# The running sums of a state-space layer spread by broadcast DMA and a GpSimd mask, in place of choosing products on TensorE

## The chip, the cores and the metric

The kernel runs on the 8 cores of one Trainium2 chip. Each core works on half of one of 4 sequences; no core speaks to another. The time is that of one execution on the device, in microseconds (us), of the slowest core.

## What is computed

One layer of a hybrid encoder over rows of 1024 values: an RMS norm, one wide projection, then retention on one part of its columns and a Mamba-2 scan (SSD) on the other, the sum of both through an output projection, and a feed-forward block. The part that matters here is the SSD scan:

```
a_cs = cumsum(dt * a)                         # per head, along the rows of a chunk
seg  = a_cs[l] - a_cs[s]
lmat = exp(where(causal, seg, -inf))
cb   = einsum('bclgn,bcsgn->bclsg', cm, bm)   # 4 groups, 4 heads each
y_diag = einsum(..., cb * lmat, xdt)
y_off  = einsum(cm, h_prev) * exp(a_cs)
y = (y_diag + y_off + xs * d_skip) * silu(z)  # then an RMS norm in 4 groups
```

Where row s of a chunk stands on the partitions and row l on the free axis, `lmat` for one head is a 128x128 tile exp(a_cs[l] - a_cs[s] + log dt[s]). The part that depends on s is one number for each partition and goes into ScalarE's bias. The part that depends on l is the same in every partition: each head's running sum has to be spread over all 128 partitions. That spreading is what the change is about.

## The kernel before

The work goes in tiles of 128 rows. A core runs NF = 32 full tiles (its own rows) and NP = 33 before them, of which it wants only the states. The program has four stages, one after the other: retention over all 65 tiles (to about 815 us of the profile), the SSD's projections and states of the earlier tiles (to about 1108 us), the SSD of the 32 full tiles (to about 1858 us), and the feed-forward block. Every engine has its own list of instructions, written out in a fixed order in Python (`pe`, `act`, `dve`, `pool`, `sp`); semaphores are the only thing that ties the lists to each other. No scheduler moves anything. So an instruction that waits holds up all that stands behind it on its engine.

The third stage is the one that is touched. For a full tile `j` the lists are:

- **TensorE**: `select(j, 0)` and `select(j, 1)`, `cb(j)`, one block of the next pair's projection (`sproj`), the output projection `outp(j - 2, 0)`, `select(j, 2)` and `select(j, 3)`, `outp(j - 2, 1)`, `ydiag` and `yoff` of both halves, and then, for the next pair of tiles, three more `sproj` with their convolutions (`conv`), `fstates(j)` and the gate's projection `zproj(j + 1)`. The projections of a pair are shared out over its two tiles, `b0` to `b0 + 3` in each.
- **ScalarE** (`act`): `spread(j, 0)`, `spread(j, 1)` (four exponentials of 128x128 each, after a table load), `take` (evicts a projection), `y_norm(j - 1, 0)`, `spread(j, 2)`, `spread(j, 3)`, `y_norm(j - 1, 1)`, then `take`, `silu`, `y_sq(j)` and `gate_silu(j + 1)`.
- **VectorE** (`dve`): `mask(j)`, `mt(j, 0)` to `mt(j, 3)` (they multiply the exponentials by `cb`), `residual`, `weigh_x`, `y_off` and `y_add` of both halves, then `tap`, `state` and `to_bf` for what comes next.
- **GpSimd** (`pool`): `decay(j)`, `halo`, `gate(j, 0)`, `gate(j, 1)`, `rs4(j)`.
- **SyncE** (`sp`) issues the transfers, transposes (`turn_ys`, `turn_xB`, `load_yr`) and plain ones (`load_pair`, `load_res`, `store_h`).

Before the stage, `f_step` takes the running sums of all full tiles (products with the triangle `U` in `piece`), splits each into three bfloat16 parts, and one DMA transpose turns them to `aT`. `select(j, g)` multiplies `aT` by a constant `sel` that is 1 in the rows of one head: TensorE so copies that head's sum to all partitions, in PSUM banks 5 and 6, and adds -30000 to blocks of 8 columns that lie before the row. What remains above the diagonal is taken out by `mask`, which multiplies `cb` by a triangle, and by `mt`, which caps the exponential at `BIG`.

## Time and profile before

| | |
|---|---|
| median of 3 runs | 2795.06 us (2791.22 to 3245.87) |
| the profiled execution | 2794.01 us |
| its span, slowest core (core 6) | 2792.3 us |
| spans of the eight cores | 2775.0 to 2792.3 us |
| mean granted TensorE clock | 0.989 to 0.992 |
| TensorE, ScalarE, VectorE, GpSimd busy | 97%, 48%, 44%, 35% of the span |
| the third stage, 1108 to 1858 us | 32 tiles |

The span runs from the first to the last instruction; the execution's own time is 1.7 us more. Times in the rows below are from the span's start, of core 6. TensorE's matmuls overlap, so its busy time shows where it has work, not how fast this goes; a start time is firmer than an end.

### The profile page before, as it was taken

The page shows a single profiled execution, that of the slowest core. Times are in us where ns is not written, and L with a number is a line of the kernel's source. Part 1 is how long each engine was busy: PE and PEld are TensorE (multiplying, and loading weights), DVE is VectorE, ACT ScalarE, POOL GpSimd, SP SyncE. Part 2 cuts the span into 40 slices and gives each one's busy share as a digit, 9 for nine tenths or more (in the row PEclk, how much of TensorE's full clock was granted, in tenths as well). Part 3 has the DMA queues.
Part 4 walks back from the last instruction along what each step waited for, and adds up shares of the span by engine and source line. Part 5 has one row for each costly group of instructions (what it writes and reads, how often), then busy time and mean ns, then how long its engine had stood idle before and what let it go on. Part 6 is the DMA issues. An engine that isn't in the chain of part 4 may idle for free.

```text
span 2792.3 us, 66442 instructions; the slowest of 8 cores (2775.0 to 2792.3 us)
## 1 busy us (share of the span) xinstructions
PE 2697.6 (97%) x23628; PEld 1799.8 (64%) x23628; DVE 1221.5 (44%) x2277; ACT 1338.9 (48%) x3060; POOL 983.3 (35%) x1358
## 2 busy tenths in 40 slices
PE   5999999999989999999999999979999999999998
PEld 2445455555558887666666666646767677777775
DVE  2335667777765555555555555531111111111111
ACT  2555544454445555777777777742323222222221
POOL 3544555555531111222222222243333333333332
PEclk9999999999999999999999999989999999999999
DMA  9886777555436546577774444394111111111110
GB/s 168 186 180 161 151 153 148 134 125 130 112 78 117 92 96 122 95 141 137 148 133 115 91 99 95 100 224 132 47 50 47 50 47 50 47 50 47 51 47 35
DMA packets 417633, 295.26 MB, mean 106 GB/s; under 512 B 348960, under 2 KB 357408, under 8 KB 416800
## 3 DMA queue, kind: packets, MB, share of 16 engines
q1 hardware_dynamic: 400832, 238.54, 36.5%
q0 software_dynamic: 16480, 52.47, 11.1%
q8 instruction: 198, 3.24, 0.5%
q14 instruction: 123, 1.01, 0.1%
HBM read 183.10 MB, written 75.76 MB: 93 GB/s over the span
## 4 chain that ended last, share of the span: by engine, by line
PE 92%; DMA 3%; DVE 1%; ACT 1%; issue 1%; POOL 1%; SPq 0%; POOLq 0%; DVEq 0%; ACTq 0%
PE ps L754 23%; PE ps L1160 16%; PE ps L1141 15%; PE ps L893 13%; PE ps L1008 8%; PE ps L918 5%; PE ps L930 4%; PE ps L975 1%; DMA arena<-arena 1%; DMA arena<-w_scr 1%; DMA arena<-xin 1%; PE ps L807 1%; DMA arena<-hnT_scr 1%; PE ps L790 1%; PE ps L792 1%
## 5 line engine op out<-in xcount | busy, mean ns | idle before, releaser
L754 PE MATMUL ps<-arena 128*128 128x512 bf16 x3104 | 694.1, 382 | 37.8 <-DMA arena<-arena 28.1
L754 PEld LDWEIGHTS ps<-arena 128*128 128x128 bf16 x3104 | 299.6, 98 | 386.2 <-issue 48.3
L1141 PEld LDWEIGHTS ps<-arena 128*128 128x128 bf16 x8192 | 461.6, 98 | 8.6 <-issue 1.3
L720 POOL TENSOR_TENSOR arena<-arena 128x512 bf16<-128x512 bf16 x256 | 278.4, 1088 | 532.0 <-ACT arena L1432 532.0
L1141 PE MATMUL ps<-arena 128*128 128x128 bf16 x8192 | 464.1, 219 | 1.0 <-DVE arena L1793 1.0
L1160 PE MATMUL ps<-arena 128*128 128x512 bf16 x2048 | 447.2, 379 | 2.2 <-DMA arena<-w_scr 2.2
L893 PE MATMUL ps<-arena 128*128 128x256 bf16 (+1 forms) x3712 | 442.8, 273 | 5.4 <-DMA arena<-hnT_scr 5.2
L1432 ACT ACTIVATE arena<-ps 128x512 bf16<-128x512 f32 x256 | 151.9, 594 | 611.0 <-PE ps L1141 528.2
L893 PEld LDWEIGHTS ps<-arena 128*128 128x128 bf16 x3712 | 360.6, 99 | 50.0 <-issue 6.6
L1160 PEld LDWEIGHTS ps<-arena 128*128 128x128 bf16 x2048 | 199.0, 98 | 236.8 <-issue 2.7
L1718 DVE SCALAR_TENSOR_TENSOR ps<-arena,ps 128x256 f32<-128x256 bf16 (+1 forms) x464 | 202.4, 482 | 235.3 <-PE ps L918 234.3
L1316 ACT ACTIVATE arena<-ps,arena 128x256 bf16<-128x256 f32 (+1 forms) x464 | 192.7, 466 | 184.7 <-DVE ps L1718 184.6
L559 POOL TENSOR_TENSOR arena<-arena 128x512 bf16<-128x512 f32 x194 | 246.9, 1275 | 84.6 <-DVE arena L1483 80.7
L1008 PE MATMUL ps<-arena 128*128 128x512 bf16 x1024 | 236.5, 385 | 12.1 <-DMA arena<-arena 12.1
L1201 ACT ACTIVATE arena<-ps,arena 128x128 bf16<-128x128 f32 x520 | 148.7, 374 | 156.1 <-PE ps L754 156.1
L1482 DVE TENSOR_TENSOR arena<-ps,arena 128x512 f32<-128x512 f32 x194 | 133.5, 688 | 195.6 <-PE ps L754 178.5
L918 PE MATMUL ps<-arena 128*128 128x256 bf16 (+1 forms) x1392 | 189.7, 272 | 11.4 <-ACT arena L1292 5.5
L1292 ACT ACTIVATE arena<-ps 128x512 bf16<-128x512 f32 (+1 forms) x232 | 138.6, 598 | 109.9 <-PE ps L893 104.3
L625 POOL TENSOR_TENSOR arena<-arena 128x512 f32<-128x512 f32 x64 | 73.9, 1156 | 323.1 <-DVE arena L1770 323.1
L1869 DVE SCALAR_TENSOR_TENSOR arena<-arena 128x1024 f32<-128x1024 f32 x32 | 60.2, 1883 | 287.5 <-POOL arena L712 287.5
L1008 PEld LDWEIGHTS ps<-arena 128*128 128x128 bf16 x1024 | 98.6, 99 | 126.6 <-issue 19.4
L918 PEld LDWEIGHTS ps<-arena 128*128 128x128 bf16 x1392 | 132.5, 98 | 43.1 <-issue 20.1
(156 smaller groups left out, 2841.1 us busy)
## 6 DMA issues: line engine op xcount, KB each, us to landing
arena<-xin SPq DMA_DIRECT2D x97, 512.0 KB, 4.3
hnT_scr<-arena SPq DMA_DIRECT2D x65, 256.0 KB, 2.9
arena<-hnT_scr SPq DMA_DIRECT2D x65, 256.0 KB, 4.7
w_scr<-w_ff POOLq DMA_DIRECT2D x16, 1024.0 KB, 12.7
hmid_scr<-arena SPq DMA_DIRECT2D x32, 512.0 KB, 3.1
arena<-hmid_scr SPq DMA_DIRECT2D x32, 512.0 KB, 3.6
out<-arena SPq DMA_DIRECT2D x32, 512.0 KB, 2.9
arena<-w_in POOLq DMA_DIRECT2D x56, 256.0 KB, 5.9
```

Source lines behind the costliest of these rows:

```text
L559: e.tensor_tensor(out=dst, in0=tA[c % 2], in1=tB[c % 2], op=ALU.add).then_inc(S["r_add"], 1)
L720: e.tensor_tensor(out=flat(uT[(U + j) % 2][:, 4 * g:4 * g + 4, :]), in0=relu[n % 2], in1=relu[n % 2], op=ALU.mult).then_inc(S["c_u"], 1)
L754: m = e.matmul(bank(c % 3), lhsT=hnT[i % 3][:, kc, :], rhs=wR[:, kc, c0:c0 + 512], start=(kc == 0), stop=(kc == 7))
L893: m = e.matmul(o, lhsT=wx[:, kc, c0:c0 + T], rhs=rhs, start=(kc == 0), stop=(kc == 7), skip_group_check=True)
L918: m = e.matmul(bank(VBANK[n])[:, k * 256 + off:k * 256 + 256], lhsT=diag[:, blk * 3 + w, :], rhs=xcb[:, blk, w + off:w + 256], start=(w == ...
L1008: m = e.matmul(bank((4, 7)[h]), lhsT=lhs, rhs=wO[:, kc, h * 512:(h + 1) * 512], start=(kc == 0), stop=(kc == 15))
L1141: m = e.matmul(bank((0, 1, 6)[n % 3])[:, k * T:(k + 1) * T], lhsT=w1g[g][:, kc, k * T:(k + 1) * T], rhs=h2T[j % 2][:, kc, :], start=(kc == ...
L1160: m = e.matmul(bank((3, 5)[h]), lhsT=uT[(U + j) % 2][:, fc, :], rhs=w2f[fc][:, h * 512:(h + 1) * 512], start=(fc == 0), stop=(fc == 31))
L1201: m = e.activation(out=v[i % 2][:, hd * DK:(hd + 1) * DK], in_=bank(c % 3)[:, k * T:(k + 1) * T], func=AF.Copy, scale=sc)
L1316: e.activation(out=o, in_=src, func=AF.Silu, bias=C("cb")[:, blk:blk + 1]).then_inc(S["s_silu"], 1)
L1432: e.activation(out=relu[n % 2], in_=bank((0, 1, 6)[n % 3]), func=AF.Relu).then_inc(S["c_relu"], 1)
L1718: m = e.scalar_tensor_tensor(out=o, in0=xcb[:, blk, 3 + off:259], scalar=C("cw")[:, blk * 4 + 3:blk * 4 + 4], in1=o, op0=ALU.mult, op1=ALU ...
```

## The change

`select`, its constant `sel` and the three-part split are gone. `piece` makes each full tile's running sums a second time, turned (heads on partitions), in f32; `f_step` copies them to `aTs`, and SyncE writes them to a scratch `aT_scr` in HBM. From there `load_sums(j)` reads, for each of the four groups `g`, the sums of four heads (512 f32 values, 2 KB) into all 128 partitions of a buffer `ab[g]`: 256 KB written for each group, 1 MB for each tile. On GpSimd `keep(j)` adds -1e30 before the diagonal (one 128x512 addition for each group). `spread` reads `ab[g]` from SBUF in place of PSUM. As the mask is now in the sums, `mask(j)` is a plain copy and `mt` a plain product. The waits that `select` had go to `yoff`.

SyncE's list for tile `j` now begins with `load_pair(u + 2)` (in every second tile) and `load_sums(j + 1)`; the load of group `g` waits for `s_LT`, the end of `spread(j, g)`. All other transfers of the tile stand behind that. GpSimd runs `keep(j + 1)` between `gate(j, 1)` and `rs4(j)`.

```diff
@@ piece, TensorE, once for each 8 full tiles @@
+                if n >= NPP:
...
+                    e.matmul(bank(7)[0:w, 0:T], lhsT=src[:, c0 * 16:c1 * 16], rhs=C("U"), start=True, stop=True, skip_group_check=True)
@@ f_step, VectorE @@
+                    e.tensor_copy(out=aTs[0:w, k - 2, :], in_=bank(7)[0:w, 0:T]).then_inc(S["b_aT"], 1)
...
-                    e.tensor_copy(out=splits[:, :, 32:48], in_=by16(to)).then_inc(S["b_v"], 1)
@@ SyncE @@
+            def load_sums(j):
...
+                for g in range(4):
+                    if j > 0:
+                        e.wait_ge(S["s_LT"], 4 * (j - 1) + g + 1)
+                    src = aT_d[j * 16 + 4 * g:j * 16 + 4 * g + 4, :].rearrange("h t -> (h t)").unsqueeze(0).to_broadcast([T, 4 * T])
+                    e.dma_start(out=flat(ab[g]), in_=src).then_inc(S[f"s_ab{g}"], 16)
@@ SyncE, tile j @@
+                if t == 1 and u + 2 < U:
+                    load_pair(u + 2)
+                if j < NF - 1:
+                    load_sums(j + 1)
                 load_yr(j)
...
-                if t == 1 and u + 2 < U:
-                    load_pair(u + 2)
@@ GpSimd @@
+            def keep(j):
+
+                for g in range(4):
+                    e.wait_ge(S[f"s_ab{g}"], 16 * (j + 1))
+                    e.tensor_tensor(out=ab[g], in0=ab[g], in1=later.unsqueeze(1).to_broadcast([T, 4, T]), op=ALU.add).then_inc(S["s_am"], 1)
...
                 if j < NF - 1:
+                    keep(j + 1)
                     rs4(j)
@@ TensorE, tile j @@
-                select(j, 0)
-                select(j, 1)
                 cb(j)
...
-                select(j, 2)
-                select(j, 3)
@@ ScalarE, spread @@
-                    m = e.activation(out=LT[:, h, :], in_=bank(5 + g % 2)[:, k * T:(k + 1) * T], func=AF.Exp,
+                    m = e.activation(out=LT[:, h, :], in_=ab[g][:, k, :], func=AF.Exp,
@@ VectorE, mask and mt @@
-                e.tensor_tensor(out=cbm, in0=bank(3).rearrange("p (g n) -> p g n", g=4), in1=tri.unsqueeze(1).to_broadcast([T, 4, T]),
-                                op=ALU.mult).then_inc(S["s_mask"], 1)
+                e.tensor_copy(out=cbm, in_=bank(3).rearrange("p (g n) -> p g n", g=4)).then_inc(S["s_mask"], 1)
...
-                e.scalar_tensor_tensor(out=lt, in0=lt, scalar=BIG, in1=cbm[:, g, :].unsqueeze(1).to_broadcast([T, 4, T]),
-                                       op0=ALU.min, op1=ALU.mult).then_inc(S["s_MT"], 1)
+                e.tensor_tensor(out=lt, in0=lt, in1=cbm[:, g, :].unsqueeze(1).to_broadcast([T, 4, T]), op=ALU.mult).then_inc(S["s_MT"], 1)
```

TensorE's list at the start of a full tile in the middle of the third stage, before: L930 is `zproj` of this tile's gate, L975 `select`, L988 `cb`, L893 `sproj`, L1008 `outp`, L1028 the first product of `ydiag`.

```order
L930 MATMUL ps<-arena 128x512 x8
L975 MATMUL ps<-arena 128x128 x8
L988 MATMUL ps<-arena 128x128 x4
L893 MATMUL ps<-arena 128x256 x16
L1008 MATMUL ps<-arena 128x512 x16
L975 MATMUL ps<-arena 128x128 x8
L1008 MATMUL ps<-arena 128x512 x16
L1028 MATMUL ps<-arena 128x128
```

The same place now: L943 is `zproj`, L978 `cb`, L906 `sproj`, L998 `outp`, L1018 `ydiag`.

```order
L943 MATMUL ps<-arena 128x512 x8
L978 MATMUL ps<-arena 128x128 x4
L906 MATMUL ps<-arena 128x256 x16
L998 MATMUL ps<-arena 128x512 x32
L1018 MATMUL ps<-arena 128x128
```

Both groups of eight small products are gone, and the two halves of the output projection follow each other with nothing between them.

SyncE's list over two full tiles, before: L367 is `load_pair`, L419 `turn_xB`, L430 `load_yr`, L440 `turn_ys`, L434 `store_h`, L424 `load_res`.

```order
L430 DMA_TRANSPOSE arena<-yr_scr 128x8x128
L440 DMA_TRANSPOSE arena<-arena 128x8x128
L434 DMA hmid_scr<-arena 128x1024
L424 DMA arena<-xin 128x1024
L367 DMA arena<-hnT_scr 128x1024 x2
L419 DMA_TRANSPOSE arena<-arena 128x12x128 x2
L430 DMA_TRANSPOSE arena<-yr_scr 128x8x128
L440 DMA_TRANSPOSE arena<-arena 128x8x128
L434 DMA hmid_scr<-arena 128x1024
L424 DMA arena<-xin 128x1024
```

SyncE now: L356 is `load_pair`, L463 `load_sums`, L419 `load_yr`, L429 `turn_ys`, L423 `store_h`, L413 `load_res`, L408 `turn_xB`.

```order
L356 DMA arena<-hnT_scr 128x1024 x2
L463 DMA arena<-aT_scr 128x512 x4
L419 DMA_TRANSPOSE arena<-yr_scr 128x8x128
L429 DMA_TRANSPOSE arena<-arena 128x8x128
L423 DMA hmid_scr<-arena 128x1024
L413 DMA arena<-xin 128x1024
L408 DMA_TRANSPOSE arena<-arena 128x12x128 x2
L463 DMA arena<-aT_scr 128x512 x4
L419 DMA_TRANSPOSE arena<-yr_scr 128x8x128
L429 DMA_TRANSPOSE arena<-arena 128x8x128
```

The pair's two loads now stand at the tile's head, and four loads of sums are ahead of `load_yr` and `turn_ys` in every tile.

GpSimd's list in one full tile, before (L617 `decay`, L610 `halo`, L625 `gate`, L631 and L633 `rs4`):

```order
L617 TENSOR_TENSOR arena<-arena 128x512 x2
L610 COPY arena<-arena 128x2x3 x4
L625 TENSOR_TENSOR arena<-arena 128x512 x2
L631 TENSOR_SCALAR arena<-arena 128x4
L633 TENSOR_TENSOR arena<-arena 128x4
```

And now (L616 `decay`, L609 `halo`, L624 `gate`, L630 `keep`, L636 and L638 `rs4`):

```order
L616 TENSOR_TENSOR arena<-arena 128x512 x2
L609 COPY arena<-arena 128x2x3 x4
L624 TENSOR_TENSOR arena<-arena 128x512 x2
L630 TENSOR_TENSOR arena<-arena 128x512 x4
L636 TENSOR_SCALAR arena<-arena 128x4
L638 TENSOR_TENSOR arena<-arena 128x4
```

Four additions of 128x512 stand between the gate and `rs4`.

## Rows read from the trace of the kernel before

**Rows 1.** The page, part 1: busy time and share of each engine, instructions.

```profile
PE 2697.6 (97%) x23628; PEld 1799.8 (64%) x23628; DVE 1221.5 (44%) x2277; ACT 1338.9 (48%) x3060; POOL 983.3 (35%) x1358
```

**Rows 2.** Windows: tiles 2 to 29; busy us by engine, clock, DMA share, GB/s.

```profile
1154.70:1818.00 663.30, 659.43 (x5265) 444.35 (x5264) 385.42 (x644) 479.31 (x1261) 178.93 (x296) 1.00 0.59 119
```

**Rows 3.** Timeline of TensorE, one tile: start us, duration, line, shape, count.

```profile
1413.79 1.89 PE L930 MATMUL ps<-arena 128*128 128x512 bf16 x8
1415.61 0.62 PE L975 MATMUL ps<-arena 64*128 64x128 bf16 x8
...
1421.69 0.62 PE L975 MATMUL ps<-arena 64*128 64x128 bf16 x8
1422.24 3.63 PE L1008 MATMUL ps<-arena 128*128 128x512 bf16 x16
...
1429.09 0.82 PE L918 MATMUL ps<-arena 128*128 128x256 bf16 x6
```

**Rows 4.** Timeline of ScalarE, the same tile; in brackets the idle time before.

```profile
1416.45 1.28 ACT L1334 ACT_TABLE_LOAD   x1
1417.74 2.17 ACT L1334 ACTIVATE arena<-ps,arena 128x128 bf16<-128x128 f32 x8
...
1420.23 0.96 ACT L1354 ACTIVATE arena<-arena 128x256 bf16<-128x256 f32 x2
1422.19 2.17 ACT L1334 ACTIVATE arena<-ps,arena 128x128 bf16<-128x128 f32 x8 [1.00 <-PE ps L975]
```

**Rows 5.** Timeline of VectorE, the same tile.

```profile
1424.53 0.69 DVE L1747 SCALAR_TENSOR_TENSOR arena<-arena 128x512 bf16<-128x512 bf16 x1 [0.34 <-ACT arena L1334]
1425.14 1.22 DVE L1733 TENSOR_TENSOR arena<-arena 128x1024 bf16<-128x1024 bf16 x1
...
1428.27 0.68 DVE L1762 TENSOR_TENSOR arena<-ps,arena 128x512 f32<-128x512 f32 x1
```

**Rows 6.** Source L1334 (`spread`): what its engine sat idle for, us, times.

```profile
  PE ps L975: 38.7, 30
```

**Rows 7.** Lines L1354 (`y_norm`) and L1316 (`silu`): ns, min/median/max.

```profile
L1354 ACT ACTIVATE arena<-arena x128: 492/557/626, 1135.9 to 1869.0; 128x256 bf16<-128x256 f32 x128
L1316 ACT ACTIVATE arena<-ps,arena x464: 359/467/494, 816.8 to 1817.8; 128x256 bf16<-128x256 f32 x151, 128x128 bf16<-128x128 f32 x4
```

**Rows 8.** Timeline of ScalarE: `y_norm` of the last tile, four in a row.

```profile
1867.81 1.70 ACT L1354 ACTIVATE arena<-arena 128x256 bf16<-128x256 f32 x4 [1.84 <-POOL arena L633]
```

**Rows 9.** Timeline of GpSimd, the tile of rows 3.

```profile
1429.95 1.16 POOL L625 TENSOR_TENSOR arena<-arena 128x512 f32<-128x512 f32 x1 [0.24 <-DVE arena L1770]
1437.67 0.19 POOL L631 TENSOR_SCALAR arena<-arena 128x4 f32<-128x4 f32 x1 [6.57 <-ACT arena L1345]
1438.01 1.03 POOL L633 TENSOR_TENSOR arena<-arena 128x4 f32<-128x4 f32 x1
```

**Rows 10.** Timeline of SyncE's queue, the tile of rows 3.

```profile
1425.28 2.07 SPq L440 DMA_TRANSPOSE arena<-arena  x1
1431.21 0.79 SPq L367 DMA_DIRECT2D arena<-hnT_scr  x2
```

**Rows 11.** DMA issues: KB each, median us from issue to landing.

```profile
arena<-hnT_scr SPq DMA_DIRECT2D x65, 256.0 KB, 4.7
```

**Rows 12.** Timelines at the stage's end, tiles 30 and 31.

```profile
1820.60 3.60 POOL L644 DMA_DIRECT2D arena<-w_scr  x4 [0.74 <-DMA arena<-arena]
1826.35 2.17 ACT L1334 ACTIVATE arena<-ps,arena 128x128 bf16<-128x128 f32 x8 [3.25 <-PE ps L975]
1829.44 1.74 SPq L440 DMA_TRANSPOSE arena<-arena  x1
1842.83 6.04 PE L1008 MATMUL ps<-arena 128*128 128x512 bf16 x16 [6.04 <-DMA arena<-arena]
1849.29 2.17 ACT L1334 ACTIVATE arena<-ps,arena 128x128 bf16<-128x128 f32 x8 [5.61 <-PE ps L975]
```

**Rows 13.** Source L816 (`piece`, f32): ns, min/median/max.

```profile
L816 PE MATMUL ps<-arena x18: 179/275/275, 354.2 to 904.8; 128*128 128x128 f32 x16, 128*128 128x16 f32 x2
```

107 lines of the change are left out of this document (41 added, 66 removed).

## The prediction

> **What bounds the kernel now.** The page comes first [rows 1]: TensorE has work in 97% of the span, the others in less than half. That makes it the first suspect, but a share is an average, and the change lies in one stage. So the second view is the windows of tiles 2 to 29 [rows 2]: 663.3 us for 28 tiles, 23.69 us each, TensorE busy in 99% of it at full clock, ScalarE in 72%, VectorE in 58%, GpSimd in 27%. What the reader should see in it is how little TensorE idles. What one can't see there is whether it sets the pace alone.
>
> For that the timelines of one tile are laid beside each other. On TensorE [rows 3] a tile goes from one `select` to the next, 23.6 us later. There is one stall: the first convolution starts at 1429.09. On VectorE [rows 5] `y_off(j, 1)`, which frees the PSUM bank for that convolution, starts at 1428.27 and takes 0.68, so it ends at 1428.95. The convolution starts as soon as that is known. Backwards from there VectorE is busy without a real gap: `weigh_x` at 1425.14, before it the last `mt` at 1424.53, which waited for ScalarE's last exponential. ScalarE [rows 4] runs without a gap from the table load at 1416.45 to the end of `y_norm` at 1421.19, then waits 1.00 us for TensorE's second `select`, and does eight exponentials. The table load follows on `gate_silu`, which follows on TensorE's `zproj` of the tile before.
>
> So there are two loops of almost the same length. One is TensorE's own work. The other goes zproj, ScalarE, VectorE's last `mt` to `y_off`, the first convolution, and by TensorE back to zproj; it has 1.00 us of slack, the wait for `select`. Over the stage this wait is 38.7 us in 30 tiles [rows 6], of which 3.25 and 5.61 belong to tiles 30 and 31 [rows 12], which leaves 29.8 us for tiles 2 to 29, or 1.07 each.
>
> **Part one: the choosing products.** From the start of a group of eight to the next work TensorE takes 0.55 us (1421.69 to 1422.24) [rows 3]. Some is lost before it too: 16 products of 512 columns last 3.63 us and 8 last 1.89, so one step is 0.22 and eight are 1.74, but from 1413.79 to the group's start at 1415.61 it is 1.82. Two groups: 1.1 to 1.3 us a tile off TensorE's own loop. If that loop alone set the pace, 28 tiles would give 36 us. But the second loop loses only its wait, 1.07 us: 29.8 us in all. TensorE will then stand longer at the first convolution, by the difference of 0.2 us and by whatever the second loop gets in addition.
>
> **Part two: the exponentials read SBUF.** This lies on the second loop, all 16 of a tile. No row has an exponential from SBUF, so it is bounded. `y_norm` reads 256 f32 from SBUF with a scale for each partition, `silu` reads 256 from PSUM with a bias for each: 557 against 467 ns in the median [rows 7]. Upper bound: the whole 90 ns for each of 16, 1.44 us a tile. Lower bound: nothing, since in a chain only the step from one to the next counts. Four `y_norm` in a row take 1.70 [rows 8] and two take 0.96 [rows 4]; three steps and one length against one step and one length gives 0.37 for a step, and PSUM's exponentials of half the width take 2.17/8 = 0.27 each [rows 4]; the other half would add 0.11, as `silu`'s short form (359 ns, its minimum) stands to its long one (467) [rows 7]. 0.38 and 0.37 are the same step. I take the lower end for the steps and add the longer length once at the end of each group of eight, 0.1 to 0.12 us: 0.25 us a tile. The row of the steps is nearer to this case than that of single lengths, because the exponentials stand in rows of eight.
>
> A rule speaks against this. The Trainium skill (VectorE: DVE Perf Modes, section on the TRN2 errata) gives ScalarE 224 cycles of fixed cost from SBUF against 172 from PSUM and says that it is exposed between instructions. 52 cycles at its 1.2 GHz are 43 ns, 0.69 us for sixteen, and by it an estimate of the stage's gain would be (1.07 - 0.69) x 28 = 11 us. No row here shows an exponential in either way; the steps of rows 4 and 8 speak for less.
>
> **Part three: mask and product on VectorE.** `mt` becomes a plain product of the same 512 values. As a scalar_tensor_tensor it takes 0.69 [rows 5]; half of the 1024-wide product `weigh_x` is 0.61. Only the last `mt` of a tile is on the loop: 0 to 0.08 us, taken as 0. `mask` comes before the tile's first exponential is done; nothing.
>
> **Part four: GpSimd.** `keep` is four products of the size of `gate`, which takes 1.16 [rows 9]: 4.6 us. Between the end of the gate and `rs4` GpSimd sits idle for 6.57 us, waiting for ScalarE's squares [rows 9]. The work fits, with 1.9 us to spare, and nobody waits for `rs4` until `y_norm`: it ends at 1439.04, and the next `y_norm` stands at 1420.23 + 23.6 = 1443.8 [rows 4], 4.8 us later. Cost nothing; without that cover each us over 6.6 would first use up those 4.8. The masked sums are ready at 1435.8, and ScalarE asks for them at 1417.74 + 23.6 = 1441.3.
>
> **Part five: SyncE and the transfers.** The four loads stand ahead of `load_yr` and `turn_ys`, and each waits for `spread(j, g)`. `turn_ys(j - 1)` could not start before `y_norm` at 1425.28 anyway [rows 10]; behind it now stand the issue of a fourth load and of `load_yr`, some 2 us. What it brings is used only in the next tile, after 1439, so that is hidden. The pair's load moves from 1431.21 [rows 10] to the tile's start; its reader starts after 1439 in both cases: nothing. A load of sums has the size of a pair's half, 256 KB in rows of 2 KB, which lands 4.7 us after its issue [rows 11]. Issued at 1420 to 1425 and wanted at 1431, it has room. The DMA share of 0.59 [rows 2] grows with 1 MB a tile.
>
> At the stage's end there is no room. GpSimd asks for four pieces of `w1`, 4 MB, at 1820.60; `turn_ys(29)`, issued at 1829.44, lands only when TensorE at last starts `outp(29)` at 1842.83 [rows 12]. That is 13.4 us for a transfer that is wanted at once. Now 1 MB of sums for tile 31 and `load_yr` come ahead of it, into the same crowd. 4 MB took from 1820.6 to 1842.8, or 0.18 MB a us, so one more MB costs about 5.5 us, less what lands in gaps: 0 to 9, I take 5. `keep(31)` is hidden behind the same wait.
>
> **Small parts.** Four more f32 products in `piece` at 0.28 [rows 13]: 1 us. Tiles 0 and 1 have no slack on ScalarE and pay 0.25 each. The splitting and its transpose lay beside other work: nothing. The last `select` of tile 31 saves 0.5.
>
> **The sum.** 28 x (1.07 - 0.25) = 23 us less, 5 + 1 + 0.5 - 0.5 = 6 more: 17 us less than the profiled execution's 2794.0, so 2777. That execution lies 1 us under the median of the runs shown, 2795.06, which leaves 2777 to 2778.
>
> **The rivals.** (a) TensorE alone sets the pace, since the second loop shrinks with it (SBUF costs nothing, the shorter `mt` gives 0.08, waits inside it were slack): 1.3 x 28 = 36 less, 3 more: 2760. For it: 99% busy. Against it: the convolution's start to within 0.15 us of `y_off`'s end. (b) The longer read from SBUF is paid at each exponential. Half of the upper bound is 0.72 a tile: 10 us less and 7 more, 2791; the whole is 1.44, 10 us more on the stage and 2811. The skill's rule above is this rival. Against it are the steps of 0.37. (c) The other side: the loads of sums are slow. 128 partitions all fetch the same 2 KB, which no transfer of the kernel before does. They come one behind the other, with the transposes in the same queue. The first may leave at about 1418.9, when half of the eight exponentials from 1417.74 are done. `keep`'s last step stands at 1431.1 + 3.5 = 1434.6 and may slip by GpSimd's 1.9 and `rs4`'s 4.8 us, to 1441.3. So four in a row may take 22.4 us, 5.6 each. From there each us per load costs 4 us a tile, some 120 us over the stage: at 6 us a load 2777 + 48 = 2825, at 7 us 2945. Against it: 4.7 us for a load of the same size, most of it waiting and overlapped with its neighbours. (d) The products saved are not saved: TensorE waits elsewhere for the same time (at `ydiag` for `mt`) and the stage stays at 23.7 us: 2800.
>
> **How the numbers follow.** The forecast's case has 0.45, (a) 0.15, (b) 0.22, (c) 0.08, (d) 0.10. Forecast and (a) and most of (b) lie in 2757 to 2803; (c) and the end of (b) lie above, and with the last fifth left out the range is 2757 to 2803. 2%, about what a measurement of this kernel can tell from no change, is 56 us: faster by that would need more than all of TensorE's saving (0.01), slower comes from (c) and from transfers that collide in ways not listed (0.07), the rest is within (0.92).
>
> **What would show it.** In the changed kernel the idle time of `spread` for another engine should be gone, the period of tiles 2 to 29 should be 22.9 us (22.4 under (a), 23.3 or more under (b), 23.7 under (d)), TensorE's stall before the first convolution should grow by some 0.5 us, and two groups of eight exponentials should take 2.2 to 2.3 us each (2.5 and more under (b)). `rs4` should still wait for the squares and not for `keep`; a load of sums should land in about 5 us; `outp(29)` should start later against its tile by about 5 us. The forecast is wrong if GpSimd's additions run much slower beside VectorE than `gate` does, or if a broadcast load has a price that no row shows.

## The result and the profile after

| | before | after |
|---|---|---|
| median | 2794.31 us of 8 | 2818.73 us of 8 |
| undisturbed executions | | five, 2798.0 to 2820.2, median 2806.6 |
| ratio after/before | | 1.0064 [1.0046, 1.0082] |
| profiled execution | 2794.01 us | 2817.27 us |
| its spans, cores 0 to 7 | 2775.0 to 2792.3 | 2774.6 to 2815.6 |

The change made the kernel slower by 0.64%, 18 us by the ratio. In some executions of any kernel here the cores of one die run at a lower clock and take longer; "undisturbed" are the others, and every ratio, and every median below this table, is taken over them alone. The time is that of the slowest core, and the profiled execution's cores already tell half of the story:

```profile
core 0: 2815.6 us, clock 0.984
core 1: 2780.2 us, clock 0.989
core 2: 2774.6 us, clock 0.991
core 3: 2786.1 us, clock 0.988
```

The median core of an execution went from 2783 to 2787 us, but the slowest core now stands 18 us from the middle of its execution instead of 6 (medians, before over the 71 executions of the kernel before in all rounds). It is not always the same core: in three of the five executions it is core 0, in the others core 2 and core 6. The page still shows little of it; answering to [rows 1], its line of busy times is

```profile
PE 2667.7 (95%) x23124; PEld 1779.2 (63%) x23124; DVE 1230.5 (44%) x2275; ACT 1355.3 (48%) x3060; POOL 1132.9 (40%) x1486
```

TensorE's 30 us less are the choosing products, GpSimd's 150 more are the masks. To find the loss, the start of `cb` is read from TensorE's timeline, tile by tile (us from one to the next, after, profiled execution):

```
core 0: 21.9 24.5 22.3 23.8 28.1 23.8 22.3 34.0 27.2 23.8 26.1 23.8 27.2 23.8 26.2 23.8 | 22.3 23.8 22.3 23.8 ... 13.3
core 2: 21.6 24.5 22.3 23.8 26.2 23.8 22.3 23.8 22.2 23.8 23.8 23.8 22.3 23.8 25.2 23.8 | 22.3 23.8 22.3 23.8 ... 13.3
core 5: 22.5 24.8 22.3 23.8 22.3 23.8 37.3 23.8 22.3 29.1 25.5 23.8 22.3 23.8 22.3 23.8 | 22.3 23.8 22.3 23.8 ... 13.3
```

Before, nearly every tile takes 23.7 and the last step 17.6. After, a clean pair takes 22.3 + 23.8, 23.05 a tile, and the last step 13.3. From tile 0 to tile 31 a clean loop takes 705 us against 726.5: 21 us won, 17 of them up to tile 30 and 4 in the last step. But all cores have long tiles of 25 to 37 us, 21 of them on the eight cores, and all of them lie in the first 16. Those are the tiles in which GpSimd issues `issue_to`'s conversions of the feed-forward weights, 2 MB read and 1 MB written at the start of each. The median core's loop takes 722 us, 17 more than a clean one. Windows of core 0 up to and from 1500 us, columns as in [rows 2]; after:

```profile
1155.00:1500.00 345.00, 311.68 (x2312) 208.20 (x2310) 187.89 (x309) 239.77 (x616) 151.37 (x205) 0.96 0.88 169
1500.00:1818.00 318.00, 307.54 (x2387) 209.36 (x2386) 197.05 (x320) 241.47 (x618) 148.97 (x192) 1.00 0.59 145
```

and the same windows of before:

```profile
1155.00:1500.00 345.00, 342.92 (x2743) 230.53 (x2742) 199.97 (x333) 249.81 (x657) 96.06 (x161) 1.00 0.64 137
1500.00:1818.00 318.00, 316.27 (x2525) 213.94 (x2523) 185.45 (x312) 229.23 (x604) 82.63 (x135) 1.00 0.41 98
```

The DMA share (last column but one) of the first window rose from 0.64 to 0.88, and the granted clock in it fell from 1.00 to 0.96 (0.97 to 1.00 on the other cores), which doesn't happen in the second window, where the long waits are missing. The 0.59 of [rows 2] was a mean over both windows.

What a long tile is made of: SyncE's queue around tile 7 of core 0 (`cb` at 1281.50, the next at 1315.50); a duration is that of the issue itself:

```profile
1255.75 5.32 SPq L408 DMA_TRANSPOSE arena<-arena  x2
1262.02 23.04 SPq L463 DMA_DIRECT2D arena<-aT_scr  x4
1285.21 1.24 SPq L419 DMA_TRANSPOSE arena<-yr_scr  x1
1286.60 2.96 SPq L429 DMA_TRANSPOSE arena<-arena  x1
```

L463 are the loads of sums, four issues that together take 1.3 us where nothing hinders them (0.32 each). Here they hold SyncE for 23 us, 22 of which are the issues themselves (0.32, 10.29, 7.97 and 3.43). Behind them stand `load_yr` (L419) and `turn_ys` (L429), whose input, the last result of `y_norm`, was ready at 1267.5, 19 us before. GpSimd (L532 is the conversion issued just ahead, L630 `keep`) and TensorE in the same tile:

```profile
1258.36 0.62 POOL L532 DMA_DIRECT2D w_scr<-w_ff  x1
...
1286.04 3.19 POOL L630 TENSOR_TENSOR arena<-arena 128x512 f32<-128x512 f32 x3 [12.55 <-DMA arena<-aT_scr]
```

```profile
1292.35 9.34 PE L998 MATMUL ps<-arena 128*128 128x512 bf16 x32 [8.72 <-DMA arena<-arena]
```

So one stretch of stuck issues delays `keep`, the exponentials (5.18 us) and y's transpose, for which the output product L998 then waits 8.72. The wait is not the whole price. The same 32 products in a clean tile, and the granted clock (last column but two) of the 10 us behind the wait:

```profile
1587.84 7.07 PE L998 MATMUL ps<-arena 128*128 128x512 bf16 x32
```

```profile
1292.00:1302.00 10.00, 9.65 (x45) 4.12 (x46) 3.52 (x6) 6.00 (x15) 4.22 (x8) 0.75 0.80 166
```

After it idled for 8.72 us TensorE ran these products in 9.34 us instead of 7.07, with a mean granted clock of 0.75, between the level of 1.2 GHz (0.50) and that of 2.4 (1.00); in the next 10 us it is back at 1.00. More often it is the transposes of x and B that are stuck, and `ydiag` (L1018) waits. TensorE's waits of core 0, tiles 2 to 29 (us, times, longest):

```profile
PE ps L1018 <- DMA arena<-arena: 14.9, 5, 3.5
PE ps L931 <- DVE arena L1748: 11.6, 13, 1.0
PE ps L998 <- DMA arena<-arena: 8.7, 1, 8.7
PE ps L978 <- ACT arena L1309: 8.3, 14, 0.6
```

The second and fourth are in every other clean tile; the first convolution waits 0.9 us for `y_off`, and `cb`, no longer covered by the first `select`, 0.55 us for `silu`. Before the change the same view has one line, 0.5 us at the convolution.

The stage's end, answering to [rows 12], core 0:

```profile
1847.65 6.46 SPq L419 DMA_TRANSPOSE arena<-yr_scr  x1
1854.32 1.86 SPq L445 DMA_DIRECT2D arena<-hmid_scr  x1
1856.33 6.75 SPq L429 DMA_TRANSPOSE arena<-arena  x1
```

```profile
1868.97 9.45 PE L998 MATMUL ps<-arena 128*128 128x512 bf16 x32 [15.14 <-DMA arena<-arena]
```

`turn_ys(29)` is issued 2.9 us after tile 31's `cb` and its issue takes 6.75 instead of 1.74. The wait of L998 for it is 11.8 to 15.1 us on the eight cores, 12.7 in the median, and was 5.1 (L1008). From `cb(31)` to the end of the program the eight cores need 951.9 us in the median, 945.8 before: 6 more. But 4 of these 6 are only moved. Before, `cb(31)` stood behind a `select` that itself waited (core 6):

```profile
1835.24 1.01 PE L975 MATMUL ps<-arena 64*128 64x128 bf16 x8 [3.00 <-DVE arena L1776]
```

Without that `select`, `cb(31)` comes 13.3 us after `cb(30)` instead of 17.6, and what is behind it waits for y's transpose instead. From `cb(30)` to the end of the program it is 965.3 us against 963.4: the end costs 2 us more, not 6.

### The profile page after: what moved, and what is told of

It reads as the page before. It is cut to its first block, busy times and chain, and to the rows that moved or that the text cites. A ratio compares the mean times of both kernels' runs of the same rounds, so it can differ in the third digit from the quotient of the medians.

```text
span 2815.6 us, 65783 instructions; the slowest of 8 cores (2774.6 to 2815.6 us)
## 1 busy us (share of the span) xinstructions
PE 2667.7 (95%) x23124; PEld 1779.2 (63%) x23124; DVE 1230.5 (44%) x2275; ACT 1355.3 (48%) x3060; POOL 1132.9 (40%) x1486
## 4 chain that ended last, share of the span: by engine, by line
PE 79%; DMA 6%; SPq 4%; ACT 4%; issue 3%; DVE 2%; POOL 1%; ACTq 0%; DVEq 0%; POOLq 0%
PE ps L761 23%; PE ps L1153 16%; PE ps L1134 15%; PE ps L906 10%; PE ps L998 5%; PE ps L931 4%; DMA arena<-arena 3%; SPq L463 2%; ACT arena L1309 1%; PE ps L943 1%; DMA hmid_scr<-arena 1%; ACT arena L1338 1%; DMA arena<-hnT_scr 1%; SPq L429 1%; DMA arena<-w_scr 1%
## 5 line engine op out<-in xcount | busy, mean ns | idle before, releaser
L906 PE MATMUL ps<-arena 128*128 128x256 bf16 (+1 forms) x3712 | 450.0, 276 | 7.9 <-DMA arena<-hnT_scr 7.8
L906 PEld LDWEIGHTS ps<-arena 128*128 128x128 bf16 x3712 | 364.7, 100 | 56.3 <-issue 9.2
L998 PE MATMUL ps<-arena 128*128 128x512 bf16 x1024 | 232.8, 386 | 29.5 <-DMA arena<-arena 29.5
L931 PE MATMUL ps<-arena 128*128 128x256 bf16 (+1 forms) x1392 | 190.8, 273 | 19.2 <-DVE arena L1748 12.4
L624 POOL TENSOR_TENSOR arena<-arena 128x512 f32<-128x512 f32 x64 | 74.0, 1157 | 323.3 <-DVE arena L1756 323.3
L998 PEld LDWEIGHTS ps<-arena 128*128 128x128 bf16 x1024 | 101.4, 99 | 149.2 <-issue 39.1
## 6 DMA issues: line engine op xcount, KB each, us to landing
w_scr<-w_ff POOLq DMA_DIRECT2D x16, 1024.0 KB, 11.1
```

The lines of the kernel that those rows point to most:

```text
L906: m = e.matmul(o, lhsT=wx[:, kc, c0:c0 + T], rhs=rhs, start=(kc == 0), stop=(kc == 7), skip_group_check=True)
L931: m = e.matmul(bank(VBANK[n])[:, k * 256 + off:k * 256 + 256], lhsT=diag[:, blk * 3 + w, :], rhs=xcb[:, blk, w + off:w + 256], start=(w == ...
L998: m = e.matmul(bank((4, 7)[h]), lhsT=lhs, rhs=wO[:, kc, h * 512:(h + 1) * 512], start=(kc == 0), stop=(kc == 15))
```

## The experiments

Theories. **1**: the long tiles come from the traffic, the sums' 1 MB a tile beside the conversions. **2**: SyncE's new order. **3**: the broadcast, 128 partitions that fetch one row.

**Conversions out of the way, the order undone, distinct rows.** First, GpSimd's conversions in the stage before:

```
                     if u >= 1 and b == 1:
                         load_wO(u)
+                issue_to(40 + u)
...
-                if j < NF // 2:
-                    issue_to(40 + 16 * (j + 1) // (NF // 2))
```

> The changed kernel with GpSimd's sixteen transfers that convert the feed-forward weights (2 MB read and 1 MB written each) issued one per pair in the stage before, instead of beside tiles 0 to 15; all else as changed. Theory 1 (the long tiles of 25 to 37 us come from the sums' 1 MB a tile and these conversions in the same DMA queues): no tile of the state loop is longer than 25 us, its first 16 tiles take 22.3/23.8 in turn like the last 16, the stage before loses up to 5 us to its own loads, and the time falls from 2818 to 2775 to 2785. Theory 2 (SyncE issues the sums and waits for the exponentials ahead of the two transposes that TensorE needs): the long tiles stay, 2810 to 2820. Theory 3 (128 partitions that read one 2 KB row of HBM are slow by themselves): the long tiles stay, 2810 to 2820.

Measured: 2919.9 us, ratio 1.0464 [1.0441, 1.0487]. In the state loop all eight cores take 22.3/23.8 throughout, 705 to 706 us, with no long tile: as theory 1 said, and against theories 2 and 3 alone, since order and broadcast are as in the changed kernel. The 5 us expected in the stage before were some 134 in the median core: TensorE's waits there, core 0,

```profile
PE ps L954 <- DVE arena L1720: 99.6, 16, 13.7
```

are for `weigh_x`, which waits for the same transposes of x and B. The rest is TensorE's own work at a lower clock. The stage in this run, and in the kernel before, core 0:

```profile
817.00:1239.00 422.00, 315.56 (x2582) 262.86 (x2579) 147.84 (x301) 159.22 (x344) 55.42 (x139) 0.87 0.65 108
```

```profile
817.00:1110.00 293.00, 282.85 (x2582) 249.41 (x2582) 152.07 (x304) 162.12 (x347) 44.41 (x121) 0.99 0.53 102
```

The same 2582 products take 316 us instead of 283, at a mean granted clock of 0.87 instead of 0.99. The conversions do to those transposes there what they do in the loop. And the issue of a load of sums, without a conversion near (ns, min/median/max; then us to landing):

```profile
L463 SPq DMA_DIRECT2D arena<-aT_scr x59: 319/320/334, 1290.7 to 1616.9; - x59
...
DMA to landing us min/median/max: 3.0/3.3/5.4
```

in the changed kernel, core 0, 1155 to 1500 us:

```profile
L463 SPq DMA_DIRECT2D arena<-aT_scr x54: 319/444/10288, 1164.0 to 1498.5; - x54
...
DMA to landing us min/median/max: 4.2/8.1/23.9
```

The issue itself grows from 0.32 to as much as 10.3 us.

The order: `load_pair` back to its place and the sums last in the tile.

```
-                if t == 1 and u + 2 < U:
-                    load_pair(u + 2)
-                if j < NF - 1:
-                    load_sums(j + 1)
                 load_yr(j)
...
+                if t == 1 and u + 2 < U:
+                    load_pair(u + 2)
                 if t == 1 and u + 1 < U:
                     turn_xB(u + 1)
+                if j < NF - 1:
+                    load_sums(j + 1)
```

> The changed kernel with SyncE's order of a tile undone: the loads of a pair's rows stand where they stood before, and the loads of the sums go last of the tile, behind the transposes of y and of x and B. Theory 2 (order): the waits of outp and ydiag for their transposes fall to those of the kernel before, 2775 to 2790. Theory 1 (traffic): the transposes are still slow to issue and to land while the conversions run, but no longer stand behind loads of 20 us in the same tile; part of the loss goes, 2795 to 2815, with tiles of over 25 us still there among the first 16 only. Theory 3: as theory 1, but the sums themselves land late, so exponentials wait, 2800 to 2825.

Measured: 2941.4, ratio 1.0534 [1.0515, 1.0553], outside all that was expected. Undoing the order costs far more than it could bring: `turn_xB` waits for the end of the tile's products, the sums then come after it and land when the exponentials should run. Every second tile takes 29 to 33 us, over the whole loop. The run moves two things at once, the sums and `load_pair`, and a later run shows that the second alone costs 1.1%. So it does not measure what the order contributes to the long tiles. An order, or a second queue, in which the transposes go first and the sums still come in time was not tried. Waits of core 0 after tile 16:

```profile
POOL arena L630 <- DMA arena<-aT_scr: 116.1, 16, 11.8
```

Distinct rows in place of the broadcast:

```
-src = aT_d[j * 16 + 4 * g:j * 16 + 4 * g + 4, :].rearrange("h t -> (h t)").unsqueeze(0).to_broadcast([T, 4 * T])
+src = aT_d.rearrange("(p q) t -> p (q t)", p=T)
```

> The changed kernel with each load of sums reading the whole 256 KB of the scratch, a row of 2 KB of its own for each partition, instead of one row of 2 KB for all 128; the sums are then not those of the tile, and the mask constant is -1e30 everywhere so that the exponentials stay finite (the output leaves out the products within a tile). Bytes, count of transfers, waits and order are as changed. Theory 3 (one row read 128 times is the slow thing): loads land in 3 us or less also beside the conversions, no tile over 25 us, 2775 to 2785. Theories 1 and 2: nothing changes, 2805 to 2820, long tiles in the first 16 as before.

Measured: ratio 1.0018 [1.0003, 1.0033], 2796 in the median of six executions. Long tiles stay, on six of eight cores and up to 32.2 us, in the same 16 tiles, but there are 10 of them instead of 21 (one profiled execution each). Loads land in 2.9 us instead of 3.3 without conversions beside them, and in 6.1 to 6.4 instead of 7.0 to 8.1 with them (core 0 and 2). The time is 10 us under the median of the changed kernel and the median core 11 us under its own, 2776 against 2787. The last kernel below, whose loop is almost clean, takes 2780, and 2770 on the median core. So the broadcast of theory 3 is four to six tenths of the loss, by the measure that is taken, but not all of it: without it the long tiles are half as many, and still there.

The control, the first edit on the kernel before:

> Control: the kernel before the change with the same sixteen conversions moved to the stage before, and nothing of the change. All theories: the kernel before has tiles of 23.7 us with and without conversions beside them, so the state loop doesn't gain, 2790 to 2800. If the conversions cost the kernel before something too, it gets faster by as much, and the gain of the first experiment has to be counted against this one.

Measured: 2929.5, ratio 1.0491 [1.0474, 1.0508]: the same 134 us are lost in the stage before, where none was expected. The state loop takes 727 to 728 us.

**How much conversion, and where.** Spread over 28 tiles:

```
-                if j < NF // 2:
-                    issue_to(40 + 16 * (j + 1) // (NF // 2))
+                if j < NF - 4:
+                    issue_to(40 + 16 * (j + 1) // (NF - 4))
```

> The changed kernel with the sixteen conversions of the feed-forward weights spread over tiles 0 to 27 of the state loop (one in 1.75 tiles instead of one a tile). Theory 1, now in the form that the first four runs left it (a long tile needs a conversion beside the loads of the sums; their traffic together makes SyncE's queue late): the sum of the long tiles falls by more than half since the queues drain between conversions, 2785 to 2800. Rival 1b (each conversion does its own harm, however far apart they are): as many long tiles, now among the first 28, 2805 to 2820. Against the kernel before theory 1 gives no difference or a gain of up to 0.3%.

Measured: two executions, 2782.8 and 2790.3, too few for an interval. One or two long tiles are left on seven of the eight cores, and not anywhere: at tiles 6, 7 and 20, 25.5 to 35.3 us. Tiles 6 and 20 are the two even tiles whose conversion follows one in the tile before. Two more conversions follow one another, at tiles 13 and 27, which are odd, and there no tile is long. Tiles 8, 10, 12, 22, 24 and 26 have a conversion and none in the tile before, and they are clean.

In the retention stage, one a tile from its full tile 12 on (`issue_to(min(56, 40 + i - NP - 11))`), with the change and on the kernel before:

> The changed kernel with the sixteen conversions moved to the retention stage, one for each of its full tiles from the twelfth on, where the trace shows TensorE busy for all of 500 to 800 us and a DMA share of 0.5. Theory 1: no tile over 25 us in the state loop, which takes 706 us from its first to its last tile as in the first experiment; if the retention stage takes the conversions without a wait of TensorE, 2775 to 2790. If its own transposes get late as those of the stage with the convolutions did (99.6 us of waits there), up to 100 us more, 2860 to 2880. Rival (the order or the broadcast): excluded as the main cause by now; 2805 to 2820 would bring them back.

> Control: the kernel before the change with the same move of the sixteen conversions to the retention stage. The state loop keeps its 728 us. If the move costs the retention stage nothing, 2785 to 2795, and the gain of the kernel with the change and the move against this one is what the change is worth without its traffic: theory 1 gives 0.3 to 0.7%. If the retention stage loses, both lose the same.

Measured: ratios 1.0101 [1.0065, 1.0137] and 1.0129 [1.0109, 1.0149], against the kernel before. The state loop is clean again, 704 us in the median core, but it begins 37 and 33 us later. TensorE waited in the retention stage 17 times for a transpose (core 0 of the first):

```profile
PE ps L782 <- DMA arena<-arena: 32.3, 17, 4.0
```

A stage in which TensorE is busy all the time, at a DMA share of 0.5, had no room for them either.

Half the loads:

```
-                for g in range(4):
+                for g in range(4 if j == 0 else 2):
                     if j > 0:
                         e.wait_ge(S["s_LT"], 4 * (j - 1) + g + 1)
```

> The changed kernel with two of the four loads of sums left out in every tile but the first (512 KB a tile instead of 1 MB); the mask still runs on all four groups, GpSimd's and ScalarE's work is all there, and the mask constant is -1e30 everywhere, so the output leaves out the products within a tile. The conversions stay where they are. Theory 1: the stalls go with the bytes, less than a half of the loss of the changed kernel's first 16 tiles is left, 2780 to 2795. Rival (GpSimd's masks beside the issue of the conversions, not the loads' bytes): no change, 2800 to 2820.

Measured: ratio 1.0002 [0.9972, 1.0032], 2789 in the median of eight executions. Half of the bytes leave 11 long tiles instead of 21 (the median core takes 2771 us, 16 less), but they don't vanish; one is 49.6 us, the longest of all. There SyncE's queue shows the plainest case:

```profile
1295.10 31.45 SPq L408 DMA_TRANSPOSE arena<-arena  x2
1326.65 2.78 SPq L463 DMA_DIRECT2D arena<-aT_scr  x2
```

The two transposes of x and B, issued in 3.3 us elsewhere, take 31.45. TensorE waits 25.2 for them. They are issued at the start of an even tile, in the same microsecond as GpSimd's conversion. No load of sums is being issued ahead of them here, so this stall is not one of SyncE's order.

**Spacing.** One conversion in every second tile, at odd tiles (`issue_to(40 + (j + 1) // 2)` in each tile), the same on the kernel before, at even tiles (`(j + 2) // 2`), and at odd tiles with `load_pair` back behind `load_res`:

> The changed kernel with one conversion at the start of every odd tile (1, 3, ... 31), none at the start of an even tile, where SyncE issues the two transposes of x and B. In the run with conversions over 28 tiles the long tiles stood at 6 and 20, where a conversion in an even tile followed one in the tile before. Theory 1 in that sharper form (the stall is SyncE's issue of these transposes, stuck while a conversion's packets and the sums fill the queues): no tile over 25 us on any core, the state loop takes 706 us, 2768 to 2780, 0.4 to 0.8% faster than the kernel before. Rival 1b (any conversion beside the sums' loads stalls with some chance, 16 of them as before): long tiles at odd tiles, 2790 to 2815.

> Control: the kernel before the change with the conversions at the start of every odd tile. It has no long tiles either way, so all theories expect no difference from the kernel before, 2785 to 2798. What the run before it gains beyond this one is the change's own worth without stalls; from the clean tiles of the changed kernel (23.05 against 23.69 us) that is 18 us in the loop, plus 4 us at its last tile's start, less 5 us in the stage before and 8 us at the end: 9 us, 0.3%.

> The changed kernel with one conversion at the start of every even tile (0, 2, ... 30), beside SyncE's transposes of x and B, none in the odd tiles. Theory 1c (a stall needs two conversions in succession, the second beside these transposes): no long tiles, 2768 to 2785, like the odd tiles. Theory 1d (a conversion beside these transposes is enough): long tiles at even tiles over the whole loop, 2790 to 2820.

> The kernel with conversions at odd tiles, and of the change the move of the loads of a pair's rows undone: they stand again behind the tile's store and load of residuals, ahead of the transposes of x and B. If the move matters, the loads wait for their place and the sums or the first product of the next pair come late: 5 to 20 us slower than the first run of this group. If it doesn't, the two are the same within 0.3%. In either case no long tiles.

Measured, ratios to the kernel before: 1.0040 [1.0026, 1.0054], 1.0025 [1.0014, 1.0035], 1.0006 [0.9996, 1.0017], 1.0150 [1.0118, 1.0182]. With the odd tiles the loop is clean on all eight cores, 704.2 to 706.5 us, as theory 1 said, and the time is no better, where 2768 to 2780 was expected. With the even tiles it is as clean (one 26.0, at tile 29), so theory 1c holds in the main: one conversion in two tiles does almost nothing here, beside the transposes or not. Nor are two in a row enough: over 28 tiles it also took an even tile for the second. The time went to the end of the stage, where the conversion of tile 31 now met the loads of weights: from `cb(30)` to the end of the program the changed kernel takes 993 us instead of 965, and the kernel before 974 instead of 963. TensorE's waits in the first of the four, core 2:

```profile
PE ps L997 <- DMA arena<-arena: 44.3, 1, 44.3
PE ps L930 <- DVE arena L1747: 12.4, 14, 0.9
```

The wait at the stage's end (L997) is 36.6 us in the median of the cores; with even tiles it is 20.2 on core 2 and 28.5 in the median. The fourth kernel shows what the early place of `load_pair` is for: 0.3% was allowed and 1.1% came,

```profile
PE ps L905 <- DMA arena<-hnT_scr: 26.2, 12, 5.4
```

since the pair's rows must come before `sproj` and, issued behind the other transfers, now land after it.

**The end.** Six conversions in the retention stage's non-full tiles 22 to 32, ten at even tiles 2 to 20 of the loop, none later; the same with two of the four loads of weights one tile later:

```
                     e.wait_ge(S["s_xB1"], 16 * U)
-                    for g in range(1, 5):
+                    for g in range(1, 3):
                         load_w1(g)
                 if j == NF - 1:
+                    for g in range(3, 5):
+                        load_w1(g)
                     e.wait_ge(S["s_pz"], 2 * NF)
```

> The changed kernel with six of the sixteen conversions at every second of the last non-full tiles of the retention stage (22 to 32), and ten at the start of the even tiles 2 to 20 of the state loop; none later, so that none is near the stage's end. Theory 1: no tile over 25 us, loop of 706 us, the end as in the changed kernel (a wait of 12 us for y's transpose), 2772 to 2783, which is 0.3 to 0.7% below the kernel before. If the retention stage's own loads and transposes suffer, some us more. Rival (the change has no worth of its own): 2788 to 2795.

> The same, and of the four loads of 1 MB of feed-forward weights that GpSimd issues at the start of tile 30, two stay there and two are issued at the start of tile 31. Theory (the wait at the end is SyncE's transpose of y stuck behind these loads and the last sums): the wait of the last but one output product for its transpose falls from 12 us to under 6, 3 to 6 us faster than the run before it. Rival (the transpose waits for its turn in SyncE's order or for its input, not for the loads): the same time, or slower if the feed-forward stage then waits for its weights.

> Control: the kernel before the change with the placement of the conversions of the first run of this group. All theories: as the kernel before, 2786 to 2796, since its loop never had long tiles. The change's own worth is the first run of this group against this one: 9 to 15 us by theory 1, nothing by the rival.

Measured: 1.0080 [1.0051, 1.0109], 1.0071 [1.0056, 1.0085], 1.0108 [1.0095, 1.0122]. The six in the retention stage cost some 23 to 28 us ahead of the loop, in all three; only the expectation of the first had left room for "some us". The first had one more long tile on core 0, tile 21 with 30.2 us. There a single conversion, with none in the tile before, did it: issued at the start of tile 20 it took 25.1 us to land, and beside it three loads of sums were stuck in their issue for 4.6 to 6.9 us. That stays rare. In these two kernels and the two with odd and even tiles there are 416 such conversions on the eight cores, and two tiles over 25 us; in the changed kernel it is 21 of 128. The wait at the end fell with the split, from 13.4 to 6.3 us in the median of the cores. Core 2 without the split and with it:

```profile
PE ps L1007 <- DMA arena<-arena: 13.5, 1, 13.5
```

```profile
PE ps L1008 <- DMA arena<-arena: 7.5, 2, 6.2
```

The time hardly followed: the ratios are 1.0080 and 1.0071, and from `cb(30)` to the end of the program the median core takes 966.8 and 965.9 us, 1 less where 3 to 6 were expected. On some cores TensorE waits later instead, for ScalarE in the feed-forward stage (6.3 us on core 3, 6.8 on core 6).

All sixteen in the loop, spaced, with the split, at tiles 0, 2, ... 12, 13, 15, ... 29; and the control:

```
+                issue_to(40 + ((j + 2) // 2 if j < 13 else min(16, 8 + (j - 13) // 2)))
```

> The changed kernel with all sixteen conversions in the state loop, one in two tiles: at the start of tiles 0, 2, ... 12, 13, 15, ... 29 (12 and 13 follow each other, the odd one second, as in the run over 28 tiles, where that pair had no long tile), and the end split (two of four loads of weights at the start of tile 31). Theory 1: almost no long tile, loop of 706 us, end 5 us shorter than in the changed kernel, 2768 to 2782, which is 0.4 to 0.8% below the kernel before. If the conversion of tile 29 still reaches into the end, 5 to 10 us of that go.

> Control: the kernel before the change with the same two moves. Its loop never had long tiles and its wait at the end was 2.4 to 6 us, so nothing to gain: 2786 to 2798. The first run of this group against this one is the change's own worth: 12 to 20 us by theory 1.

Measured: 0.9980 [0.9960, 1.0000] and 0.9971 [0.9948, 0.9994]. The state loop is clean on all eight cores, 705 us. The median core takes 2770 us against 2779 in the control, but the slowest stands 13 us from the middle against 5.5, so the times are equal, where 12 to 20 us were expected between them. What differs between the cores is TensorE's wait at the end for transposes, 10.4 to 31.5 us in all. Without the conversion at tile 29 (seven pieces of the second matrix instead of eight, the last at tile 27):

> The changed kernel with the end split as before and fifteen conversions instead of sixteen (the last two of the second weight matrix take 768 rows instead of 512, so that seven do the work of eight), at the start of tiles 0, 2, ... 12, 13, 15, ... 27 and none later. Theory (the last conversion reaches into the end of the stage): the wait at the end falls to 5 to 10 us on every core, cores within 12 us of each other, 2768 to 2778, 0.5 to 0.8% faster than the kernel before. Rival (the end is late for another reason, the loads of weights or the last sums alone): waits of 10 to 30 us stay, 2780 to 2790.

Measured: 2780.1 us, six executions from 2775.4 to 2783.1, ratio 0.9959 [0.9946, 0.9973]; 2768 to 2778 had been expected. It beats both kernels: 11 us under the one before, 26 under the changed one's 2806.6. The wait at the end is 5.8 to 8.1 us on seven of eight cores and 11.1 on core 6, core 0's being

```profile
PE ps L999 <- DMA arena<-arena: 8.1, 2, 6.2
```

Two cores have a tile of 25.5 and 26.6 us, at tile 26, behind the first of the larger conversions. These stand alone too: conversions of one and a half times the size lengthen a tile without one in the tile before. The median core takes 2770 us, the slowest stands 8 us from the middle, 7 in the kernel before. Its control (the kernel before with this last placement) was not run; the nearest, with tile 29's conversion, took 2786 us, 0.29% under the kernel before, so of the 11 us some 8 would come with the spacing and the split alone and 3 to 6 are the change's own; on the median core the change's own part is 9 us, 2770 against 2779.

What the change is worth where its loop is clean can be read from the five pairs that differ in nothing else (medians in us, changed minus before):

| conversions | changed | before | slowest core | median core |
|---|---|---|---|---|
| in the stage before | 2919.9 | 2929.5 | -10 | -12 |
| in retention, all 16 | 2818.2 | 2828.0 | -10 | -9 |
| six in retention, ten in the loop | 2812.0 | 2820.2 | -8 | -17 |
| odd tiles, to tile 31 | 2802.0 | 2800.0 | +2 | +7 |
| loop, spaced, to tile 29, end split | 2785.3 | 2786.2 | -1 | -9 |

No pair decides it alone, their intervals overlap, but where no conversion runs near the end the change brings 8 to 10 us, 0.3%. Where one does, the longer wait at the end takes that back.

## Why the prediction was wrong

Forecast 2777 (2757 to 2803), measured 2818.7 (2806.6 undisturbed), on the other side of no change. The step that failed is **part five**: "it has room. The DMA share of 0.59 grows with 1 MB a tile." It put what the loads of sums do to the other transfers of the loop at nothing, and gave no reason but the time to land of a load of the same size. The runs showed 17 us of long tiles on the median core, 8 to 34 across the cores of the profiled execution, and a slowest core that stands 11 us further from the middle.

**What bounds the kernel, part one, part two.** Two loops of near equal length: borne out. The `spread` no longer waits for TensorE. TensorE's own part of a tile fell by 1.4 us (a clean pair of 46.1 without its waits of 0.9 and 0.55 is 22.3 a tile, before it was 23.7 without a wait), where 1.1 to 1.3 was forecast. The clean period is 23.05 against the 22.9 forecast. The difference is the price of SBUF. Eight exponentials, answering to [rows 4], core 0 of after, L1327:

```profile
1611.13 2.44 ACT L1327 ACTIVATE arena<-arena 128x128 bf16<-128x128 f32 x8
1613.48 0.57 ACT L1285 ACTIVATE arena<-ps 128x512 bf16<-128x512 f32 x1
1613.96 0.89 ACT L1347 ACTIVATE arena<-arena 128x256 bf16<-128x256 f32 x2
1614.76 2.43 ACT L1327 ACTIVATE arena<-arena 128x128 bf16<-128x128 f32 x8
1617.10 0.89 ACT L1347 ACTIVATE arena<-arena 128x256 bf16<-128x256 f32 x2
```

and what follows on the second group of [rows 4] in the kernel before, which starts at 1422.19:

```profile
1424.20 0.95 ACT L1354 ACTIVATE arena<-arena 128x256 bf16<-128x256 f32 x2
```

A group takes 2.44 against 2.17, 0.54 a tile where 0.25 was taken: between the forecast and rival (b). By that alone the period would be 23.2; some 0.1 comes back because the second group now starts on the heels of `y_norm` (1614.76, before that has ended at 1614.85) and no longer after a wait.

The price is paid at each instruction, also in a row of eight. Eight starts of exponentials take 1617.10 - 1614.76 = 2.34 us now and took 1424.20 - 1422.19 = 2.01: a step of 0.29 against 0.25. From the first to the last start of a group, seven steps, it is 2.04 to 2.06 us against 1.76, 40 to 43 ns a step. The group as a whole grows by only 0.27 because its last instruction is shorter, 0.385 against 0.41. The estimate of 43 ns that the prediction drew from the Trainium skill (VectorE: DVE Perf Modes, section on the TRN2 errata) was right, and the trace agrees with it. For the stage's gain, (23.69 - 23.05) x 28 = 18 us were measured, between the 11 that the prediction worked out from that rule and its own 23.

The trace of the kernel before held the same. The choice rested on two divisions that mix a step with a length. 2.17/8 = 0.27 holds the longer last instruction; the step is 0.25. And 0.37 for a step of `y_norm` took four of 0.49 against two of 0.56; their starts lie 0.40 apart. 0.40, less 0.11 for the other half width, against 0.25 is 0.04 us, the price that was measured.

The first convolution's wait grew as said, to 0.9 us, but in every other tile only; and a wait of `cb` for `silu` (0.55) that `select` had covered was not foreseen. Cover lost by a removed instruction is the pattern.

**Part three** as forecast in size, nothing on the loop. `mt` stayed at 0.69 though a plain product; the bf16 copy of the state beside `keep` went from 0.69 to 1.14, off the loop:

```profile
1603.45 1.14 DVE L1770 CAST arena<-arena 128x1024 bf16<-128x1024 f32 x1
```

**Part four** held in clean tiles: four additions take 4.2 to 4.7 us, and `rs4` waits for the squares (1.9 us).

**Part five, the loop.** Loads were priced by how long one takes to land, 4.7 us; with nothing beside them they take 3.3. What was not priced is what is issued beside and behind them while other transfers are under way. The profile had it: windows of the first and the second half of the stage would have shown shares of 0.64 and 0.41 behind the mean of 0.59, GpSimd's 3 MB a tile in the first, and the page the landing of 12.7 us of a conversion. Rival (c) saw slow loads of sums as the danger, but as a steady price in every tile with a threshold of 5.6 us. In fact their median landing passed that threshold in the first 16 tiles and most of these tiles stayed clean, since landings overlap; what hurt was a rare blocked issue on the one queue that also carries TensorE's transposes. The broadcast, its reason, carried four to six tenths of the loss. The Trainium skill (DMA: Bandwidth & Descriptors, section "Issuing engines are not separate DMA queues") says that transfers started by different engines run on the same 16 DMA engines and interleave; that GpSimd's conversions delay SyncE's transposes agrees with it. It adds that the time to initiate one is "usually small relative to the DMA itself"; here it was up to 10.3 us for a load that landed 23.4 us after the start of its issue, and 31.45 for two transposes.

**Part five, the end.** 5 us forecast, with 0 to 9 around it; 2 measured in the median over the cores from `cb(30)` on (14 on core 0), and 3 to 6 in the first three pairs of the table above. The wait itself grew from 5.1 to 12.7 us. That the crowd at the loads of weights makes it is shown by the split, which halves it; that this crowd costs the program time is not, since the split brought 1 us.

**Small parts.** The start of the loop moved by 0.6 us in the median core, 1 forecast.

**The sum.** On the median core of the profiled execution: 17 us won up to tile 30 if all tiles were clean, 17 lost again to long tiles, 2 to the end, 1 ahead, so some 3 us slower. The rest is the slowest of eight cores, each with long tiles of its own. That an execution's time is a maximum was nowhere in the sum: with every mean right it would still have been some 11 us short, by which the slowest core moved away from the middle (from 6 to 18 us). Term by term, the 30 us from 2777 to 2806.6 are roughly 5 of a smaller gain in clean tiles, 17 of long tiles and 11 of the maximum, less 3 at the end.

## What to carry to other kernels

Before a transfer is added to a loop, read the DMA share by windows, not over the stage, and ask what stands behind it in its issuing engine's list: an issue can be stuck for 10 us and more, and with it transfers that the bound engine needs. Bulk work in the background (conversions, prefetch) wants gaps of a tile between its pieces and none ahead of a stage's end. On eight cores, a rare stall costs what it costs the unluckiest core, so judge a change by the middle core and by the slowest. And the step of a row of instructions is read from their starts; a row's length divided by its number holds the length of the last one.

## What the runs showed of the hardware that was not expected

- The issue of a plain load on SyncE takes 0.32 us, and up to 10.3 when a conversion and other loads are under way; two SBUF transposes take 3.3 us, and up to 31.45.
- 3 MB of conversion cost a stage with TensorE 100% busy and a DMA share of 0.5 some 2 us each (17 waits, 32.3 us), and the stage of convolutions 6 us each (16 waits, 99.6 us), by way of transposes. There another 33 us went to the granted clock, 0.87 instead of 0.99 over the stage.
- The same conversions with a tile between them cost almost nothing in the loop (2 tiles over 25 us beside 416 conversions); in successive tiles, beside the loads of sums, they lengthen single tiles by 2 to 27 us (21 over 25 us beside 128).
- An exponential of 128x128 f32 that reads SBUF starts 0.29 us after the one before it, one that reads PSUM 0.25, 43 ns less; the last of a row is 0.385 and 0.41 us long.
- After a wait of 8.7 us TensorE took 9.34 us for 32 products that take 7.07 elsewhere, at a mean granted clock of 0.75 over 10 us.
- A load that all partitions take from one row of 2 KB lands in 3.3 us, from rows of their own in 2.9.
- Why an issue is stuck for tens of microseconds in one tile and not in the next, on one core and not on its neighbour, stays open. No view shows what it waits for; that the queues are full is a guess from the DMA share of 0.88.
